# Expert stream: GELU, gate product and diagonal for each slot alone, on ScalarE

### What is the reference?

```python
u = jnp.take(u_tab, eidx, axis=0)
act = jax.nn.gelu(jnp.einsum('thkd,td->thk', u, xb).astype(F32), approximate=False)
coef = (gate * act).astype(xb.dtype)
vv = jnp.take(v_tab, eidx, axis=0)
return jnp.einsum('thk,thkd->td', coef, vv)
```

### What was edited?

ScalarE waits for the dot of one slot and then does its GELU, its product with the gate (a Copy with a scale) and its diagonal, one after the other. The products with the gate leave VectorE. VectorE's own weighted sums stand two slots behind their dot (BEHIND). TensorE's products stand three slots behind instead of four (LAG), and `on_dve` begins after slot 9 of a tile instead of slot 8. Both gathers, the buffers and the ring of four diagonals are kept.

```diff
-GRP = 2
 HELD = FRONT
-LAG = 4
+LAG = 3
+BEHIND = 2
...
-    return 2 * LAG < c % NSLOT < NSLOT - 1 and any(...)
+    return 3 * LAG < c % NSLOT < NSLOT - 1 and any(...)
...
-        def diagonals(p):
-            act.wait_ge(f["coef"], number(t, lo) // GRP + p + 1)
-            for n in range(lo + GRP * p, lo + GRP * (p + 1)):
-                if not on_dve(number(t, n)):
-                    at = self.on_pe(number(t, n)) - 1
-                    some(act, f["v_used"], at - DIAGS + 1)
-                    act.activation(g["diag"][:, at % DIAGS, :], g["ident"][:, :], ACT.Copy, scale=g["coef"][:, n:n + 1]).then_inc(f["diag"], 1)
+        def diagonal(n):
+            c = number(t, lo + n)
+            of = slice(lo + n, lo + n + 1)
+            by = g["gate_s"][:, of] if group(t) else g["gate"][:, t % HELD, of]
+            act.wait_ge(f["dotted"], c + 1)
+            act.activation(g["acts"][:, of], g["dots"][:, of], ACT.Gelu).then_inc(f["gelu"], 1)
+            act.wait_ge(f["gelu"], c + 1)
+            act.activation(g["coef"][:, of], g["acts"][:, of], ACT.Copy, scale=by).then_inc(f["coef"], 1)
+            if not on_dve(c):
+                at = self.on_pe(c) - 1
+                act.wait_ge(f["coef"], c + 1)
+                some(act, f["v_used"], at - DIAGS + 1)
+                act.activation(g["diag"][:, at % DIAGS, :], g["ident"][:, :], ACT.Copy, scale=g["coef"][:, of]).then_inc(f["diag"], 1)
...
-            if n % GRP == GRP - 1:
-                if n >= GRP:
-                    diagonals(n // GRP - 1)
-                act.wait_ge(f["dotted"], number(t, lo + n) + 1)
-                of = slice(lo + n + 1 - GRP, lo + n + 1)
-                act.activation(g["acts"][:, of], g["dots"][:, of], ACT.Gelu).then_inc(f["gelu"], 1)
+            diagonal(n)
...
-        def coefficients(p):
-            pair = number(t, lo) // GRP + p + 1
-            dve.wait_ge(f["gelu"], pair)
-            of = slice(lo + GRP * p, lo + GRP * (p + 1))
-            by = g["gate_s"][:, of] if group(t) else g["gate"][:, t % HELD, of]
-            dve.tensor_tensor(g["coef"][:, of], g["acts"][:, of], by, ALU.mult).then_inc(f["coef"], 1)
-            for n in range(lo + GRP * p, lo + GRP * (p + 1)):
-                if on_dve(number(t, n)):
-                    weighted(n, pair)
...
-            if n % GRP == 0 and n >= GRP:
-                coefficients(n // GRP - 1)
+            if n >= BEHIND and on_dve(c - BEHIND):
+                weighted(lo + n - BEHIND)
```

More of the change, by code:

```diff
@@ L1126, in on_dve @@
 def on_dve(c):
-    return 2 * LAG < c % NSLOT < NSLOT - 1 and any(a <= c < b and c % few in some for a, b, few, some in EVERY)
+    return 3 * LAG < c % NSLOT < NSLOT - 1 and any(a <= c < b and c % few in some for a, b, few, some in EVERY)
 class Attention:
@@ L2137, in slot @@
                 act.activation(g["PS"][:, self.HBANK:self.HBANK + 2, :].rearrange("p b c -> p (b c)"), rows, ACT.Copy).then_inc(f["h2_psum"], 1)
-            if n % GRP == GRP - 1:
-                if n >= GRP:
-                    diagonals(n // GRP - 1)
-                act.wait_ge(f["dotted"], number(t, lo + n) + 1)
-                of = slice(lo + n + 1 - GRP, lo + n + 1)
-                act.activation(g["acts"][:, of], g["dots"][:, of], ACT.Gelu).then_inc(f["gelu"], 1)
-        def flush():
-            diagonals((hi - lo) // GRP - 1)
+            if n == 0 and group(t):
+                act.wait_ge(f["packed"], 16 * 8)
+            elif n == 0:
+                act.wait_ge(self.r["gate_ready"], t + 1)
+            diagonal(n)
         def finish():
@@ L2157, in finish @@
             act.activation(g["ye"][:, :], g["ye"][:, :], ACT.Copy, scale=g["sse"][:, 0:1]).then_inc(f["yn"], 1)
-        return slot, flush, [finish()] if k else []
+        return slot, None, [finish()] if k else []
     def tensor(self, pe, k):
@@ L2186, in vector, with weighted @@
         SK = PS[:, :, :].rearrange("p b c -> p (b c)")
-        def coefficients(p):
-            pair = number(t, lo) // GRP + p + 1
-            dve.wait_ge(f["gelu"], pair)
-            of = slice(lo + GRP * p, lo + GRP * (p + 1))
-            by = g["gate_s"][:, of] if group(t) else g["gate"][:, t % HELD, of]
-            dve.tensor_tensor(g["coef"][:, of], g["acts"][:, of], by, ALU.mult).then_inc(f["coef"], 1)
-            for n in range(lo + GRP * p, lo + GRP * (p + 1)):
-                if on_dve(number(t, n)):
-                    weighted(n, pair)
-        def weighted(n, pair):
+        def weighted(n):
             c = number(t, n)
-            dve.wait_ge(f["coef"], pair)
+            dve.wait_ge(f["coef"], c + 1)
             dve.wait_ge(self.v_in[c % RV_], 16 * (c // RV_ + 1))
@@ L2213, in slot @@
                     dve.wait_ge(self.h2_in[t % 2], self.h2_loads(t))
[L2214 to L2217, removed]
                 if in_psum(t):
@@ L2224, in slot @@
                                      accum_out=g["dots"][:, lo + n:lo + n + 1]).then_inc(f["dotted"], 1)
-            if n % GRP == 0 and n >= GRP:
-                coefficients(n // GRP - 1)
+            if n >= BEHIND and on_dve(c - BEHIND):
+                weighted(lo + n - BEHIND)
         def flush():
-            coefficients((hi - lo) // GRP - 1)
+            for n in range(hi - BEHIND, hi):
+                if on_dve(number(t, n)):
+                    weighted(n)
         def finish():
```

### What did one profiled run look like?

How to read it: one execution, slowest core, us unless ns; L and a number is a source line. 1 busy time by engine, 2 the same in 40 slices (tenths; PEclk the granted TensorE clock), 3 DMA queues, 4 the chain that set the end, 5 groups by cost and what they waited for, 6 DMA issues and landing times.

```text
span 4063.7 us, 37034 instructions
## 1 busy us (share of the span) xinstructions
PE 3197.5 (79%) x11151; PEld 1733.0 (43%) x11151; DVE 2580.5 (64%) x5819; ACT 1092.9 (27%) x2832; POOL 2289.6 (56%) x2217
## 2 busy tenths in 40 slices
PE   7989686688769887985678886597698779769766
PEld 2437453455346434662344434253254235225322
DVE  1327346389879557885677676757656756855764
ACT  2223241122125212432354321221221122222112
POOL 0013000577767567566654574577777777777774
PEclk9999798799979898997899988799999999999998
DMA  9232331999999899889987899899999999999997
GB/s 343 104 138 102 135 140 60 395 330 326 346 345 373 315 344 377 284 316 353 348 287 258 311 343 353 298 410 409 395 405 406 394 401 409 402 394 410 409 363 299
DMA packets 387134, 1303.43 MB, mean 321 GB/s; under 512 B 42757, under 2 KB 47133, under 8 KB 385914
## 3 DMA queue, kind: packets, MB, share of 16 engines
q0 software_dynamic: 308080, 1120.70, 72.5%
q1 hardware_dynamic: 75146, 170.27, 11.3%
q10 hardware_dynamic: 3712, 10.09, 0.7%
HBM read 1270.18 MB, written 35.05 MB: 321 GB/s over the span
## 4 chain that ended last, share of the span: by engine, by line
PE 25%; POOL 17%; DMA 17%; DVE 11%; issue 9%; ACT 2%; SPq 1%; DVEq 0%; ACTq 0%; POOLq 0%
DMA ubuf<-in_peer_u,idx 14%; PE PS L2176 11%; POOL vbuf L2054 9%; POOL ubuf L2051 8%; DVE ubuf L2223 4%; PE PS L2544 3%; PE PS L1820 2%; PE PS L1495 2%; DMA wq<-in_peer_wq 1%; PE PS L1431 1%; PE PS L2541 1%; DVE yacc L2205 1%; DMA ubuf<-in_peer_u,idx_s 1%; PE PS L1467 1%; PE PS L2891 1%
## 5 line engine op out<-in xcount | busy, mean ns | idle before, releaser
L2176 PE MATMUL PS<-vbuf,diag 128*128 128x512 f32 x3612 | 1772.6, 632 | 382.2 <-ACT diag L2126 309.5
L2054 POOL DMA_INDIRECT vbuf<-in_peer_v,idx x1024 | 1083.9, 1059 | 666.0 <-PE PS L2176 411.7
L2051 POOL DMA_INDIRECT ubuf<-in_peer_u,idx x1024 | 1069.8, 1045 | 391.9 <-issue 283.6
L2176 PEld LDWEIGHTS PS<-vbuf,diag 128*128 128x128 f32 x3612 | 687.2, 202 | 1212.2 <-issue 666.1
L2223 DVE SCALAR_TENSOR_TENSOR ubuf<-ubuf,PS 128x1024 f32<-128x1024 f32 x544 | 663.8, 1220 | 530.2 <-DMA ubuf<-in_peer_u,idx 471.7
L2223 DVE SCALAR_TENSOR_TENSOR ubuf<-ubuf,h2e 128x1024 f32<-128x1024 f32 x512 | 622.7, 1221 | 276.9 <-DMA ubuf<-in_peer_u,idx 276.1
L2126 ACT ACTIVATE diag<-ident,dots 128x128 f32<-128x128 f32 x903 | 320.1, 394 | 916.5 <-DVE dots L2193 889.0
L2143 ACT ACTIVATE dots<-dots 128x2 f32<-128x2 f32 x528 | 106.9, 203 | 983.8 <-DVE ubuf L2223 983.2
L1820 PEld LDWEIGHTS PS<-h2T,wq 128*128 128x128 f32 x2304 | 291.9, 193 | 108.8 <-issue 103.2
L1820 PE MATMUL PS<-h2T,wq 128*128 128x128 f32 x2304 | 294.9, 276 | 12.6 <-ACT qhT L1765 7.4
L482 PE MATMUL PS<-w_in_sb,hT 128*128 128x512 f32 (+1 forms) x512 | 203.0, 556 | 3.7 <-DVE hT L507 2.7
(11 more groups left out here) (446 smaller groups left out, 3460.9 us busy)
## 6 DMA issues: line engine op xcount, KB each, us to landing
wq<-in_peer_wq SPq DMA_DIRECT2D x12, 2048.0 KB, 33.7
ubuf<-in_peer_u,idx POOLq DMA_INDIRECT x1024, 7.7
vbuf<-in_peer_v,idx POOLq DMA_INDIRECT x1024, 7.5
w_in_sb<-in_w_in SPq DMA_DIRECT2D x7, 2048.0 KB, 19.9
wst<-in_w_in SPq DMA_DIRECT2D x7, 2048.0 KB, 16.6
wada<-in_w_ada SPq DMA_DIRECT2D x5, 2048.0 KB, 14.9
wq<-in_w_ada SPq DMA_DIRECT2D x5, 2048.0 KB, 9.2
sh<-pre_scratch SPq DMA_DIRECT2D x12, 768.0 KB, 5.7
```

The lines of the kernel that those rows point to most:

```text
L2051: pool.indirect_dma_start(out=g["ubuf"][:, c % RU, :], out_offset=None, in_=d["peer_u"][0], in_offset=bass.IndirectOffsetOnAxis(ap=at, axi ...
L2054: pool.indirect_dma_start(out=g["vbuf"][:, c % RV_, :], out_offset=None, in_=d["peer_v"][0], in_offset=bass.IndirectOffsetOnAxis(ap=at, ax ...
L2176: last = pe.matmul(PS[:, h, :], g["diag"][:, (at - 1) % DIAGS, :], g["vbuf"][:, c % RV_, h * 512:(h + 1) * 512], start=(n == 0), stop=(n = ...
```

### What were the times without the change?

| | |
|---|---|
| median of 3 runs | 4065.96 us (4063.82 to 4081.87) |
| profiled execution, its own time | 4065.4 us |
| span of its profile | 4063.7 us |
| TensorE busy | 3197.5 us (79%) |
| VectorE busy | 2580.5 us (64%) |
| ScalarE busy | 1092.9 us (27%) |
| GpSimd busy | 2289.6 us (56%) |
| HBM traffic | 1303 MB, 321 GB/s over the span |

### What happened to the run time?

Change in run time: +0.3%.

The changed kernel is slower by 0.3%: 4082.41 us (median of 20 runs, 4070.96 to 4095.51) against 4068.79 us (20 runs), ratio 1.003, 95% interval 1.002 to 1.0041. The forecast was 4020 us, faster; the time lies inside the stated range of 3955 to 4085 us, near its upper end, but the kernel moved the other way.

The account below looks back on a forecast made before the run. DMA was taken to bound the late stretch; room between 711 and 2540 us gave a 150 us ceiling (95 plus 55), a third expected as gain. Likeliest 4020 us, range 3955 to 4085 us.

Parts of the forecast that it names:

- the late stretch has no room: Expert stream, 3250 to 3960 us: DMA share 1.01, already 0.99 from 2540 us on, so its last part cannot gain.
- a vbuf buffer comes free sooner: Expert stream's vbuf gather, held 322.5 us by TensorE's product: a slot comes free one to two slots sooner.
- a third of a ceiling of 150 us: Between 711 and 2540 us: at DMA share 0.99, 95 us plus 55 us could be saved; a third was expected.
- VectorE gains 80.5 us of products and 51 us of waits: VectorE in the expert stream: loses 512 small products, 80.5 us, with 51 us of waits.
- ScalarE's added work is covered: ScalarE between 711 and 2540 us: 528 more GELUs and 1056 scalings, some 320 us; busy only 30% to 45%.
- The way to the other side: Attention: GELUs split exponentials and ScalarE holds attention up, ending near 4130 us; slower by over 0.5%, chance 0.17.
- 70 more table loads: ScalarE in attention: a GELU every slot splits the exponentials, adding some 70 loads of 1.28 us each.
- the ring of diagonals: ScalarE, now only one slot ahead of the diagonal ring, holds attention up, with as much waiting as the added loads.

### Why was the prediction wrong?

**The main cause.** The change is two things that work against each other. Moving TensorE's expert products one slot earlier pays: alone in the kernel before it gave 4051.27 us (ratio 0.9955). Taking GELU, gate product and diagonal singly, each at its own slot in ScalarE's order, costs more: with TensorE left four slots behind, the rest of the change took 4114.57 us (ratio 1.0113). What costs in it is where ScalarE waits. In each slot it now stands at VectorE's newest dot, and the work of other stages behind it comes late. Putting the same operations one slot later in ScalarE's order, and nothing else, gave 4034.28 us, 48 us less than the changed kernel and faster than the kernel before. In attention it can be followed: VectorE waits for ScalarE's exponentials 58.1 us against 21.9 us before, and the 20 heads that run beside the stream lose 32 us. Over the 64 slots in which most of them lie, the changed kernel loses 28.6 us against the kernel before. TensorE's mean granted clock fell there from 0.94 to 0.89, and it was busy 11 us longer; no run tells how much of the loss is the clock's. Of the gain of the one slot some half comes before these slots, where the other stages were not told apart.

**That the late stretch has no room** (DMA share about 1). Nearly: from slot 512 on the changed kernel won 12 us over some 1450 us. TensorE's earlier products go with it: the kernel before with these alone won 9 us there, up to slot 1024, and the changed kernel without them lost 5.5 us.

**That a vbuf buffer comes free sooner, and that this pays a third of a ceiling of 150 us.** The first half held: from 800 to 2500 us GpSimd's wait for TensorE's product fell by 108 us, and its longest from 16.4 us to 10.0 us. The sum did not: its wait for VectorE's dot, which frees the buffers of the other gather, rose by 105 us. That trade alone is not the loss, for with TensorE's earlier products alone the first wait fell by 109 us, the second rose by 84 us, and the kernel was 21 us faster. The ceiling from the DMA share was no estimate of a gain. The best kernel found is 47 us faster than the one before (4025.18 us, ratio 0.9882), close to the forecast gain, but it has ScalarE's operations one slot later, TensorE's products two slots behind and VectorE's sums three, so it is no proof of this sum; there GpSimd waits 237.8 us for the dots.

**That VectorE gains 80.5 us of products and 51 us of waits.** The products went. VectorE no longer waits for each pair's GELU, but it waits 36 us more for exponentials (58.1 - 21.9 us) and 28.6 us for the coefficients of its own weighted sums. The waits changed their place on the same two engines.

**That ScalarE's added work is covered because it is busy only 30% to 45%** (23% to 46% by the trace, from 711 to 2540 us). This is the step that failed: the sum put ScalarE's new place at nothing. It did not fail through the work. Its busy time rose by 485 us, more than the 320 us forecast: the scalings take 294 ns, not 200 (311 us in all), the added GELUs 106 us, the diagonals, no longer made in overlapping pairs, 43 us, and 19 more table loads 24 us. But with the scalings left out of the kernel that has ScalarE one slot later the time stayed within the noise (4032.05 us against 4034.28 us). It failed because an engine that runs in order can be late with little work: what counts is what it waits for ahead of work that others need. One wait for the newest dot, added to the kernel before with no work at all, made it slower by 0.46% (4088.2 us).

**The way to the other side** named in the forecast was near the truth in kind: a GELU in every slot splitting attention's exponentials and ScalarE holding attention up. Its prices were not. Its sum does not come out either: 90 us of loads and 90 us of waiting, less a gain of 50 us, end near 4196 us and not 4130 us. It named 70 more table loads, and there were 19; the ring of diagonals, which it blamed too, costs nothing that can be seen in the changed kernel: six diagonals in place of four gave 4082.12 us. Five of the added loads stand before exponentials, and the two exponentials of a head lie 0.93 us further apart, but the kernel with ScalarE one slot later has the same (0.95 us) and is fast, so this part alone does not make the loss. On such splitting the Trainium skill, page "ScalarE: Activation LUTs", section "Rules for kernel authors", says to do all work of one table set before switching; here the loads rose from 192 to 211, and no run took only them away.

### What carries over to other kernels?

When work of several stages is woven on engines that run in order, look not only at how soon an operation can start but at what the engine must stand still for at that place, and at who needs what comes next. In this kernel an operation that consumes a result of another engine was better placed a slot after that result than right at it: a slot's delay to the consumer cost little, while standing at the newest dot cost 48 us. The same holds the other way round: when ScalarE was moved two slots later, VectorE's sums stood at the newest coefficient until they were moved a slot too, which gave 39 us back. And a bundle of moves should be timed part by part: here the earlier products of TensorE, one constant, gave 21 us alone, and the rest of the bundle hid it.

### What did the runs show of the hardware?

On one column of 128 partitions a Copy with its scale in memory takes longer on ScalarE than a GELU: 294 ns against 202 ns. The Trainium skill, page "ScalarE: Activation LUTs", section "What ACT_TABLE_LOAD costs", says that each operand given as a pointer to one value for each partition adds about 93 ns; the trace agrees, with 92 ns between these two, of which only the Copy has such an operand. The same section puts a change of table at 1283 ns and about 1380 ns of draining; every load here took 1283 ns, but one that starts at 2039.85 us is followed by its exponential at 2041.14 us, 1.29 us later, and no draining shows there. In the changed kernel's trace the next instruction starts within 1.35 us of the load's start in 187 of 210 cases, and in 186 of these the instruction before the load had ended less than 0.1 us ahead of it.
